# Second block: latent projections in eight interleaved jobs, attention queued after two of them, other gaps, buffers and engines

### What is the reference?

```python
def _mixer_inputs(h, tabs, w_in, q_norm_w, kv_norm_w, w_uq, w_ukv):
    p = h @ w_in                      # q_da, k_da, v_da, c_q, c_kv, k_rope
    ...
    c_q = _rmsnorm(p[..., o3:o4], q_norm_w)
    c_kv = _rmsnorm(p[..., o4:o5], kv_norm_w)
    q_mla = heads(c_q @ w_uq, MLA_HEADS)      # 384 -> 8 heads of 128 + 64 (rope)
    kv = heads(c_kv @ w_ukv, MLA_HEADS)       # 256 -> 8 heads of 128 + 128
    ...

def _diff_attend(q, k, v, lam):       # 8 heads, halves of 64
    s1 = einsum(q1, k1) * DA_SCALE
    s2 = einsum(q2, k2) * DA_SCALE
    w = softmax(s1) - lam * softmax(s2)
    return einsum(w, v)

def _softmax_attend(q, k, v, scale):  # 8 latent heads
    return einsum(softmax(einsum(q, k) * scale), v)

    # then: o_da = _rmsnorm(o_da, subln_w) * (1 - lambda_init)
    x = x + g1 * (concat(o_da, o_mla) @ w_o)
```

### What does the change do?

The two latent jobs become eight of one block each, in the order x_uq0, x_ukv0, x_uq1, x_ukv1, and so on; the attention line is queued behind x_ukv0. Each of the first four differential heads has 4 steps of gap in place of 3, the fifth 3 in place of 2. The odd units of x_k0, x_v0, x_q1, x_k1 and x_v1 get their `wlo` from GpSimd. The squares of the differential output are summed by VectorE, one head later, in place of ScalarE. `pTl` is dropped: the turned probabilities go back into `pl`. Buffers of the latents move, and with them one wait (`ck`, on ctx_ukv). Shown without the renaming of events and without the job loops of ScalarE, VectorE and GpSimd, which are changed as TensorE's is.

```diff
@@ -190,8 +190,8 @@
-        ("x_uq", t["w_uq_2"][0], QR // P, uq),
-        ("x_ukv", t["w_ukv_2"][0], KR // P, ukv),
+        *((f"x_u{n}{b}", t[f"w_u{n}_2"][0], K // P, [part[b]])
+          for b in range(4) for n, K, part in (("q", QR, uq), ("kv", KR, ukv))),
...
@@ -391,7 +391,7 @@
-        ckhi, cklo = at("ckhi", 128, [P, 2, S], F32R), at("cklo", 130, [P, 2, S], F32R)
+        ckhi, cklo = at("ckhi", 20, [P, 2, S], F32R), at("cklo", 22, [P, 2, S], F32R)
...
@@ -399,15 +399,15 @@
-        pl = [at(f"pl{i}", kb_, [P, 2 * S]) for i, kb_ in enumerate((118, 122, 126, 16))]
-        pTl = [at(f"pTl{i}", kb_ + 2, [P, 2 * S]) for i, kb_ in enumerate((118, 122, 126, 16))]
+        pl = [at(f"pl{i}", kb_, [P, 2 * S]) for i, kb_ in enumerate((118, 120, 16, 18))]
+        DA_GAP = (4, 4, 4, 4, 3, 2, 2, 2)
...
-        da_junk = [at(f"djunk{tt}", kb_, [P, P], BF16) for tt, kb_ in enumerate((20.5, 20.75))]
+        da_junk = [at(f"djunk{tt}", kb_, [P, P]) for tt, kb_ in enumerate((20.5, 21))]
...
@@ -425,7 +425,7 @@
-        rounded, split = signal("rounded"), signal("split")
+        rounded, split, split_p = signal("rounded"), signal("split"), signal("split_pool")
...
@@ -474,9 +474,17 @@
-                      ("hx", 0): "out_b", ("h2", 0): "out_d", ("mix_d", 0): "x_v1"}
+                      ("hx", 0): "out_b", ("h2", 0): "out_d", ("mix_d", 0): "x_v1", ("ck", 0): "ctx_ukv"}
...
+
+        BESIDE_ATTENTION = ("x_k0", "x_v0", "x_q1", "x_k1", "x_v1")
+
+        def by_pool(u):
+            return units[u].block.job in BESIDE_ATTENTION and u % 2 == 1
+
+        def split_of(u):
+            return split_p if by_pool(u) else split
...
@@ -569,7 +577,7 @@
-                yield from pe.wait_ge(split, u)
+                yield from pe.wait_ge(split_of(u), u)
...
@@ -804,10 +812,10 @@
-                yield from pe.wait_ge(taken_a, ("x_uq", h // 2))
-                for job in ("ctx_ukv", "x_ukv"):
-                    yield from pe.wait_ge(taken_a, (job, h // 2))
-                    yield from pe.wait_ge(taken_d, (job, h // 2))
+                yield from pe.wait_ge(taken_a, (f"x_uq{h // 2}", 0))
+                for event in (("ctx_ukv", h // 2), (f"x_ukv{h // 2}", 0)):
+                    yield from pe.wait_ge(taken_a, event)
+                    yield from pe.wait_ge(taken_d, event)
...
@@ -824,7 +832,7 @@
-                    ins = nc.tensor.matmul(bank[:, 0:P], pTl[i][:, c * P:(c + 1) * P], vml[:, c, h * P:(h + 1) * P], start=(c == 0), stop=(c == 3))
+                    ins = nc.tensor.matmul(bank[:, 0:P], pl[i][:, c * P:(c + 1) * P], vml[:, c, h * P:(h + 1) * P], start=(c == 0), stop=(c == 3))
...
@@ -849,7 +857,7 @@
-                yield from pauses(3 if h < AH // 2 else 2)
+                yield from pauses(DA_GAP[h])
...
@@ -968,7 +973,12 @@
-            pe.side.append(attention())
+            for b in range(4):
+                yield from pe_linear(f"x_uq{b}", (cqhi, cqlo), "cq", False, 2, finish=pe_finish_uq)
+                yield from pe_linear(f"x_ukv{b}", (ckhi, cklo), "ck", False, 2, finish=lambda block: pauses(1))
+                if b == 0:
+                    yield from pe.drain(pe.post)
+                    pe.side.append(attention())
...
@@ -1314,7 +1324,7 @@
-                    yield from act.wait_ge(mla_p, (h - 2, tt, "turned"))
+                    yield from act.wait_ge(mla_p, (h - 2, tt, "out"))
...
@@ -1335,18 +1345,12 @@
-                yield from pauses(3 if h < AH // 2 else 2)
+                yield from pauses(DA_GAP[h])
...
-                yield from act.wait_ge(da_d, (tt, h, "out"))
-                if h:
-                    yield from act.wait_ge(da_a, (tt, h - 1, "square"))
-                nc.scalar.activation(da_junk[tt][:, :], mix_d[:, tt, h * P:(h + 1) * P], ACT.Square,
-                                     accum_out=stat(("da", "ss"), NT * AH, 1)[:, tt * AH + h:tt * AH + h + 1]).then_inc(
-                    *da_a.mark((tt, h, "square")))
...
@@ -1565,7 +1571,7 @@
-            if u >= len(units):
+            if u >= len(units) or by_pool(u):
...
@@ -2072,7 +2078,7 @@
-                nc.vector.tensor_copy(pTl[i][:, :], bank).then_inc(*mla_d.mark((h, tt, "turned")))
+                nc.vector.tensor_copy(pl[i][:, :], bank).then_inc(*mla_d.mark((h, tt, "turned")))
...
@@ -2087,6 +2093,15 @@
+
+            def square(h):
+                rows = mix_d[:, tt, h * P:(h + 1) * P]
+                yield from dve.wait_ge(da_d, (tt, h, "out"))
+                if h:
+                    yield from dve.wait_ge(da_d, (tt, h - 1, "square"))
+                nc.vector.tensor_tensor_reduce(out=da_junk[tt][:, :], in0=rows, in1=rows, scale=1.0, scalar=0.0, op0=ALU.mult, op1=ALU.add,
+                                               accum_out=stat(("da", "ss"), NT * AH, 1)[:, tt * AH + h:tt * AH + h + 1]).then_inc(
+                    *da_d.mark((tt, h, "square")))
...
@@ -2105,11 +2120,14 @@
-                yield from pauses(3 if h < AH // 2 else 2)
+                yield from pauses(DA_GAP[h])
...
-                yield PAUSE
+                if h:
+                    yield from square(h - 1)
+                yield PAUSE
+            yield from square(AH - 1)
...
@@ -2336,7 +2351,7 @@
-                    yield from dve.wait_ge(da_a, (tt, AH - 1, "square"))
+                    yield from dve.wait_ge(da_d, (tt, AH - 1, "square"))
...
@@ -2410,8 +2430,21 @@
+        def pool_split(u):
+            if u >= len(units) or not by_pool(u):
+                return
+            unit_ = units[u]
+            j, n = u % SPLIT_SLOTS, unit_.nk * unit_.block.width
+            yield from pool.wait_ge(rounded, u)
+            nc.gpsimd.tensor_tensor(wlo[:, j, 0:n], raw[:, u % RAW_SLOTS, 0:n], whi[:, j, 0:n].bitcast(F32), ALU.subtract).then_inc(
+                *split_p.mark(u))
+
+        def pool_unit(u):
+            yield from pool_split(u + AHEAD)
+            yield from pool_ada(u)
+
         def pool_linear(job, finish=None, rate=1):
-            yield from linear(pool, job, pool_ada, finish, rate)
+            yield from linear(pool, job, pool_unit, finish, rate)
...
@@ -2559,7 +2596,7 @@
-                    yield from sp.wait_ge(split, u - RAW_SLOTS)
+                    yield from sp.wait_ge(split_of(u - RAW_SLOTS), u - RAW_SLOTS)
```

More of the change, by code:

```diff
@@ L778, in pe_finish_uq @@
             yield PAUSE
-            yield from pe.wait_ge(rope_d, ("x_uq", block.number))
+            yield from pe.wait_ge(rope_d, (block.job, 0))
             for tt in range(NT):
                 ins = nc.tensor.transpose(lin_bank[block.bank][1][:, tt * P:(tt + 1) * P], stage_c[:, tt, 0:P], ident[:, :])
-            ins.then_inc(*rope_p.mark(("x_uq", block.number)))
+            ins.then_inc(*rope_p.mark(block.job))
             yield PAUSE
@@ L872, in emptied_by @@
                 return [taken_d]
-            if job in ("x_uq", "out_a", "out_b", "out_d", "down"):
+            if job in ("out_a", "out_b", "out_d", "down") or job[:4] == "x_uq":
                 return [taken_a]
@@ L958, in pe_program @@
             yield from pe.drain(pe.side)
-            yield from pe_linear("x_uq", (cqhi, cqlo), "cq", False, 2, finish=pe_finish_uq)
-            yield from pe_linear("x_ukv", (ckhi, cklo), "ck", False, 2, finish=lambda block: pauses(1))
-            yield from pe.drain(pe.post)
             def attention():
@@ L1277, in finish @@
             def finish(block):
-                b = block.number
+                b = block.number if block.job == "ctx_ukv" else int(block.job[-1])
                 yield from act_take(block, lin_bank[block.bank][0][:, :].rearrange("p (c s) -> p c s", c=2), knT[:, 2 * b:2 * b + 2, off:off + S])
@@ L1290, in act_finish_uq @@
         def act_finish_uq(block):
-            b, banks = block.number, lin_bank[block.bank]
+            b, banks = int(block.job[-1]), lin_bank[block.bank]
             yield from act.wait_ge(lin, block.units[-1])
@@ L1295, in act_finish_uq @@
             yield PAUSE
-            yield from act.wait_ge(rope_p, (block.job, b))
-            copy_a(qrT[:, b, :], banks[1][:, 0:S]).then_inc(*taken_a.mark((block.job, b)))
+            yield from act.wait_ge(rope_p, block.job)
+            copy_a(qrT[:, b, :], banks[1][:, 0:S]).then_inc(*taken_a.mark((block.job, 0)))
         def rope_dest(block, c):
@@ L1522, in act_program @@
             yield from act.drain(act.side)
-            yield from act_linear("x_uq", act_finish_uq)
-            yield from act_linear("x_ukv", act_finish_ukv(S))
-            yield from act.drain(act.post)
             def attention():
@@ L1541, in attention @@
                     yield PAUSE
-            act.side.append(attention())
+            for b in range(4):
+                yield from act_linear(f"x_uq{b}", act_finish_uq)
+                yield from act_linear(f"x_ukv{b}", act_finish_ukv(S))
+                if b == 0:
+                    yield from act.drain(act.post)
+                    act.side.append(attention())
```

(24 more changed lines are left out.)

### Where does the old version spend its time?

How to read it: one execution, slowest core, us unless ns; L and a number is a source line. 1 busy time by engine, 2 the same in 40 slices (tenths; PEclk the granted TensorE clock), 3 DMA queues, 4 the chain that set the end, 5 groups by cost and what they waited for, 6 DMA issues and landing times.

```text
span 3351.9 us, 42521 instructions
## 1 busy us (share of the span) xinstructions
PE 3238.3 (97%) x17130; PEld 2744.7 (82%) x17130; DVE 2185.8 (65%) x2995; ACT 1485.8 (44%) x1936; POOL 199.8 (6%) x279
## 2 busy tenths in 40 slices
PE   7999999999999999999999999999887999999998
PEld 5888887888888888888888778877666988888786
DVE  6787778776666666666666656565656776667444
ACT  6434544454444444444444455443444444444343
POOL 1100001000010000000000100000021000000000
PEclk9999999999999999999999999999998999999999
DMA  7887667977677776777676656553444556656764
GB/s 256 274 254 231 188 195 239 313 233 249 204 246 225 226 225 215 225 225 225 217 222 212 233 192 196 172 141 95 123 147 132 175 184 188 187 185 188 232 194 158
DMA packets 470405, 688.96 MB, mean 206 GB/s; under 512 B 26272, under 2 KB 311968, under 8 KB 468928
## 3 DMA queue, kind: packets, MB, share of 16 engines
q1 hardware_dynamic: 435584, 551.89, 52.5%
q0 software_dynamic: 34624, 134.35, 12.7%
HBM read 673.55 MB, written 12.60 MB: 205 GB/s over the span
## 4 chain that ended last, share of the span: by engine, by line
PE 89%; DVE 5%; ACT 3%; issue 1%; DMA 1%; POOL 0%; SPq 0%; ACTq 0%; DVEq 0%; POOLq 0%
PE lin L587 24%; PE lin L604 15%; PE lin L606 15%; PE lin L605 15%; PE lin L588 12%; DVE wlo L1573 2%; ACT whi L987 1%; PE psS L711 1%; PE psS L733 1%; PE lin L595 1%; PE psS L552 1%; PE lin L596 1%; PE lin L597 1%; PE psM L626 1%; DVE stats L2096 0%
## 5 line engine op out<-in xcount | busy, mean ns | idle before, releaser
L1573 DVE TENSOR_TENSOR wlo<-raw,whi 128x1024 fp32r<-128x1024 f32 (+2 forms) x1056 | 1281.9, 1215 | 1054.7 <-ACT whi L987 1051.1
L987 ACT ACTIVATE whi<-raw 128x1024 fp32r<-128x1024 f32 (+2 forms) x1056 | 1106.8, 1049 | 1414.3 <-PE lin L606 796.1
L587 PE MATMUL lin<-h_both,whi 128*128 128x512 f32 x1280 | 452.3, 399 | 0.0
L588 PE MATMUL lin<-h_both,wlo 128*128 128x256 f32 x1280 | 359.5, 281 | 0.0
L587 PE MATMUL lin<-hb_both,whi 128*128 128x512 f32 x896 | 321.5, 402 | 0.0
L587 PEld LDWEIGHTS lin<-h_both,whi 128*128 128x128 f32 x1280 | 240.5, 188 | 60.1
L587 PE MATMUL lin<-hk_both,whi 128*128 128x512 f32 x768 | 276.5, 402 | 0.0
L1664 DVE SCALAR_TENSOR_TENSOR acc_x<-raw_ada,csil,acc_x 128x512 f32<-128x512 f32 x360 | 268.6, 746 | 0.0
L604 PE MATMUL lin<-whi,ha_both 128*128 128x512 f32 x640 | 257.7, 403 | 4.4 <-DVE ha_both L1603 4.4
L606 PE MATMUL lin<-whi,ha_both 128*128 128x512 f32 x640 | 250.7, 392 | 0.0
L588 PE MATMUL lin<-hb_both,wlo 128*128 128x256 f32 x896 | 250.4, 279 | 0.0
(11 more groups left out here) (532 smaller groups left out, 5792.0 us busy)
## 6 DMA issues: line engine op xcount, KB each, us to landing
raw_ada<-in_w_ada POOLq DMA_DIRECT2D x192, 512.0 KB, 5.2
raw<-in_w_up SPq DMA_DIRECT2D x176, 512.0 KB, 3.5
raw<-in_w_in_b SPq DMA_DIRECT2D x160, 512.0 KB, 4.6
raw<-in_w_in_a SPq DMA_DIRECT2D x128, 512.0 KB, 3.8
raw<-in_w_kv SPq DMA_DIRECT2D x128, 512.0 KB, 4.5
raw<-in_w_in SPq DMA_DIRECT2D x88, 512.0 KB, 3.7
raw<-in_w_down SPq DMA_DIRECT2D x88, 512.0 KB, 4.6
raw<-in_w_mem_kv SPq DMA_DIRECT2D x64, 512.0 KB, 4.7
```

Of the source, the lines that this page charges most:

```text
L587: nc.tensor.matmul(banks[c].rearrange("p (a s) -> p a s", a=2), wh, both[:, :, k, :], start=first, stop=False)
L588: ins = nc.tensor.matmul(banks[c][:, 0:S], wl, xhi[:, k, :], start=False, stop=last)
L987: return nc.scalar.activation(out, in_, ACT.Copy)
L1573: nc.vector.tensor_tensor(wlo[:, j, 0:n], raw[:, u % RAW_SLOTS, 0:n], whi[:, j, 0:n].bitcast(F32), ALU.subtract).then_inc(*split.mark(u))
```

### How long did it take before?

| | |
|---|---|
| time, median of 3 runs | 3354.54 us (3351.93 to 3355.32) |
| the profiled execution's own time | 3353.2 us |
| its span | 3351.9 us, granted TensorE clock 0.987 |
| busy in the span | PE 97%, PE weight load 82%, DVE 65%, ACT 44%, POOL 6% |
| chain that ended last | PE 89%, DVE 5%, ACT 3% |

### Did it help?

New time over old: 0.9980, so close to no change.

The changed kernel takes 3346.40 us (median of 20 runs, 3341.88 to 3354.23) beside 3352.93 us for the kernel before (20 runs). The ratio is 0.9980, with a 95% interval of 0.9974 to 0.9986: about 6.5 us faster, where 3338 us was forecast.

What follows compares the result with a forecast made beforehand. TensorE was taken as the bound as long as its work is interleaved well. Gains of 10 us (drain) and 10 us (idle beside the differential heads) less 4 us (latent jobs) made 16 us, so 3338 us, range 3325 to 3353.

Steps and rivals of the forecast that it cites:

- The drain of attention behind out_l: Attention left behind out_l: drained steps fall from nine to five, at some 2.5 us a step, giving about 10 us.
- Idle time beside the differential heads: Of roughly 20 us that TensorE idles beside the differential heads, half comes back, 10 us, with wider gaps and relieved engines.
- The latent jobs: Beside the short x_uq and x_ukv units, VectorE's added latent work and a wait for a rotation lose 4 us.
- wait for the rotation behind only three units: In the latent jobs, the drain behind only three units waits for a rotation; part of the 4 us lost.
- VectorE becomes the limit of this stage: In the latent jobs, maxima, copies, scalings and axial rotations make VectorE the limit; part of the 4 us lost.
- the low clock in the drain: TensorE is busy 11.5 of 20 us at a clock of 0.57 while attention drains behind out_l.
- The way to a slower kernel: ScalarE's rounding late, GpSimd's subtractions don't fit: 20 units each make TensorE wait 1.5 us, costing 30 us; slower had 0.10.
- the 2.8 that was worked out: GpSimd's time for one unit's subtraction, about 2.8 us; with the rounding near 4 us, fitting within two TensorE units.
- ScalarE's 39.9 us in front of the squares: In the differential heads, ScalarE waits 39.9 us before the squares; moved to VectorE, it no longer stands there.

### Why was the prediction right in direction and wrong in size?

The forecast was 3338 us, a gain of 16 us, with 3325 to 3353 us as its range. The kernel takes 3346.4 us against 3352.9, a gain of about 6.5 us (ratio 0.9980, 0.9974 to 0.9986). The direction was right and the time lies in the range, but the gain is less than half of the forecast.

The main cause of the gain is the earlier start of attention, and it pays only together with one of two reliefs: the squares on VectorE in place of ScalarE, or half of the subtractions beside attention on GpSimd in place of VectorE. With attention queued late again and everything else as in the change, the kernel took 0.9997 of the time before (0.9988 to 1.0005). With the early start and wide gaps but no relief it took 0.9999 (0.9990 to 1.0008); with both reliefs, attention late and the gaps narrow, 1.0003 (0.9994 to 1.0012). The early start with wide gaps and only the squares moved took 0.9984 (0.9975 to 0.9993), with only the subtractions moved 0.9985 (0.9976 to 0.9994), with both 0.9980. So nothing is additive here: the early order takes idle time out of the drain and puts some of it beside the latent jobs and x_k0 to x_v1, and either relief takes that second part away.

**The drain of attention behind out_l, forecast 10 us.** Counting steps told the shape well: the drain fell from 25.0 to 10.4 us. But four steps of 2.5 us were booked as gain, and a drained step is partly work that has to be done elsewhere. TensorE's busy time in the drain fell by 8.4 us, which moved, and its idle time by 6.2 us, which was saved there. Part of the 8.4 us was slow work: two of the drain's groups of eight products with the values took 1.78 and 2.07 us at a granted clock of 0.67 for the stage, where most such groups beside the heads took 1.05 or 1.16.

**Idle time beside the differential heads, forecast 10 us: the step that failed.** The forecast was that half of some 20 us of TensorE's idle time there comes back, since a wider gap gives the chain from scores to turned weights more room. From x_k0 to out_l the idle time was 17.7 us before and 17.2 after: 0.6 us back (rounded). The wait that was read, 13.5 us for ScalarE's copy, is behind that gap, not in it: all eight such waits are of the second token tile, whose copy stands in ScalarE's order behind the first tile's exponentials at every gap, and they are 13.1 us after the change. Other waits did shrink. From x_k0 to x_v1, 6.7 us of waits for finished heads, for weights and for the first tile's copy became 1.6. But more of the attention line now lies in this stretch: the second tile's waits in it grew from 2.1 us (two) to 4.9 (three), and waits for an exponential of the latent heads and for a turned query came, 1.8 us together. With attention begun late, wide gaps took 5.5 us of idle time from beside the heads and put 5.3 into the drain, and the kernel took 0.9997 of the time before, against 1.0003 with narrow ones. By the count of steps they are the price of the early start: with narrow ones the fifth head would come to the values of x_v1 before their last unit. The early start with narrow gaps was not tried, so this is argued and not shown.

Removing the collision of the two tiles was tried by setting the second one three steps behind instead of two. The eight waits fell from 13.1 to 1.2 us, but waits for the weights grew from 0.9 to 11.4 us, 5.8 of them since the second tile's weights now fell behind the first tile's maxima in VectorE's order, and the kernel took 0.9984 of the time before. What a placement without either collision would give is not known.

**The latent jobs, forecast 4 us lost.** Idle time there grew from 6.1 to 8.3 us, 2.2 us lost. The forecast's wait for the rotation behind only three units came, 3.6 us where it had been 2.7, and a wait of 1.8 us for the first exponentials. That VectorE becomes the limit of this stage is not borne out: it was busy 38 of 65.5 us.

**The clock, not in the sum.** From the first x_uq unit to the first out_d unit the two traces differ by 9.5 us. Idle time explains 4.5 us of it (6.2 + 0.6 - 2.2, rounded). The other 5.0 us is the same number of matmuls at a granted clock of 0.97 instead of 0.94. out_l shows it best: with 8.0 to 8.2 us of idle time in six of the kernels it took 74.1 and 74.4 us at a clock of 0.98, 75.6 and 75.7 at 0.95, 76.9 and 77.0 at 0.93. The forecast named the low clock in the drain but priced only steps and idle microseconds, and left out that matmuls behind a wait may run slow. Which waits are followed by a slow stretch stays open: behind one of 2.07 us in the kernel before, the next 4 us had a granted clock of 0.63, and behind one of 2.08 us in the kernel with the squares on ScalarE 1.00. With one profile per kernel, how much of the 5.0 us is the change's and how much chance is open too.

**The way to a slower kernel, 3368 us.** The forecast's fear was that GpSimd's subtractions come too late, so that each makes TensorE wait 1.5 us. GpSimd needs 2.44 us for a unit, less than the 2.8 that was worked out, and TensorE never waited for a rest. GpSimd's share cost something else, which was not foreseen: it holds VectorE up (below).

**Why one relief is as good as the other.** With neither, TensorE waits 7.3 us from x_k0 to x_v1 for the turned weights, with either or both 4.5 to 4.9 us, and this accounts for the fall of the idle time there from 11.2 to 8.7 to 9.2 us. At the longest of these waits, 3.64 us, ScalarE holds the rounding of the next weights until it has squared a finished head (3.67 us of waiting for it), VectorE waits 1.42 us for the rounding in order to subtract, and the maxima that the exponentials and the copy need come behind. Moving the squares away takes the 1.42 us out of this chain, and the wait is 2.36 us. Moving the subtraction away takes the 1.42 us and the subtraction (1.22 us) out, but the maxima's next instruction then runs beside GpSimd and takes 0.93 us instead of 0.17, and the wait is 1.76 us. Both cut the same link, so their effects do not add up. The forecast had read ScalarE's 39.9 us in front of the squares, and the harm was not in these but in what stood behind them. The gain of both over one (0.9980 against 0.9984 and 0.9985) is within the intervals.

### What carries over to other kernels?

A drain's length is not what can be won by starting earlier: its idle part is, and what its work costs more at a low clock, and the moved work brings idle time along to where it goes, unless the engines that it meets there have room. When a wait for an engine recurs, ask which of two interleaved streams it always hits and what stands in front of it in that engine's queue; a gap elsewhere in the chain doesn't move it, and another offset has to be checked at every gap for the next collision. Two reliefs that cut the same link of a chain are not to be added up, and here neither gave anything before the early start needed the room.

### What did the runs show of the hardware?

A VectorE instruction that meets a running two-input GpSimd instruction can stand still until that one ends. From the changed kernel's timeline:

```profile
2404.07 2.39 POOL L2439 TENSOR_TENSOR wlo<-raw,whi 128x1024 fp32r<-128x1024 f32 x1 [9.38 <-ACT whi L997]
2404.54 0.68 DVE L2111 TENSOR_REDUCE stats<-psM 128x1 f32<-128x512 f32 x1
2405.25 1.24 DVE L2114 TENSOR_SCALAR stats<-stats 128x2 f32<-128x2 f32 x1
```

The reduction from PSUM ran at its usual 0.68 us beside GpSimd. The two-column operation on SBUF, 0.17 us elsewhere, took 1.24 us and ended 0.03 us after GpSimd did; ScalarE's exponential waited for it and started at 2406.53. The sixteen such operations (one per head and token tile) took 7.3 us, against 2.9 with the subtractions all on VectorE. The combination of the two probabilities, which reads two SBUF tensors, took at most 753 ns there; in the changed kernel its times are (min, median, max, in ns):

```profile
L2121 DVE SCALAR_TENSOR_TENSOR p<-p,stats,p x16: 750/752/2685, 2355.3 to 2521.1; 128x512 f32<-128x512 f32 x16
```

The longest began at 2355.34, behind GpSimd's subtraction of 2355.08 (2.40 us), and ended 0.55 us after it.

The Trainium skill ("SBUF — State Buffer", the section "SBUF: two separate sides") says that VectorE (in a two-port mode or, against a GpSimd operation that reads SBUF, with two SBUF inputs) and GpSimd take a shared pair of ports as an exclusive lock: whichever starts first has it for its whole instruction, and the other is blocked. The trace agrees: 1.24 us where 0.17 is usual, and 2.69 where 0.75 is.
